# Filter spectra split by the parity of time, and attention values weighed one turn later

### What does this kernel compute?

```python
def hyena_filter_spectra(n, ffn_w_in, ffn_w_hid, ffn_b, sin_freq, ffn_w_out):
    ...
    hid = jnp.sin(sf[2] * (hid @ ffn_w_hid[1].astype(f32) + fb[2]))
    filt = (hid @ ffn_w_out.astype(f32)).reshape(n, 2, HYENA_ORDER, D_MODEL)
    ...
    filt = filt * jnp.exp(-t * deltas)[:, None, None, :]
    fwd, bwd = filt[:, 0], filt[:, 1]
    kern = jnp.concatenate([fwd, jnp.zeros_like(fwd[:1]), jnp.flip(bwd[1:], 0)], 0)
    return jnp.fft.rfft(kern, axis=0)

def hyena_mixer(h, w_in, conv_w, conv_b, ...):
    ...
    for o, gate in enumerate((x1, x2)):
        zf32 = z.astype(jnp.float32)
        conv = jnp.fft.irfft(jnp.fft.rfft(zf32, n=2 * n, axis=1) * spec[None, :, o], n=2 * n, axis=1)[:, :n]
        z = gate * (conv + zf32 * sk[o]).astype(h.dtype)
    return z @ w_out

def diff_attention(q, k, v, lam):
    ...
        s = jnp.einsum('bqhmd,bkhmd->mbhqk', q_blk, k).astype(jnp.float32) * scale
        p = jax.nn.softmax(s, axis=-1)
        a = (p[0] - lam * p[1]).astype(v.dtype)
        return jnp.einsum('bhqk,bkhe->bqhe', a, v)
```

### Which lines change?

The hidden layer's times are read with a stride of two, so that filter tile 0 holds the even times and tile 1 the odd ones. Each spectrum group then multiplies one 128x128 matrix by one tile, for the lower 128 frequencies. The four products (cosine and sine, even and odd) are stored as before; in the Hyena layer POOL makes the lower half's and the upper half's parts of them by sums and differences, and DVE waits for these. The table with the matrices for this is smaller. In the attention loop a pair's values are weighed one turn later, directly after the scores and ahead of the filter groups; the sums of squares, their root and the second clamp move by one turn.

```diff
+    low = np.arange(P)[None, :]
+    tt, kk = np.arange(N)[:, None], np.concatenate([low, N - 1 - low], 1)
     ph = (2 * kk + 1) * tt * math.pi / (2 * N)
+    split = [f((2 * low + 1) * (2 * low.T + r) * math.pi / (2 * N)) for f in (np.cos, np.sin) for r in range(2)]
...
-    return t, np.concatenate(fwd + inv + [decay], 1).astype(np.float32)
+    return t, np.concatenate(fwd + inv + split + [decay], 1).astype(np.float32)
...
+        KSUM = [view(6144 + D * o, D) for o in range(2)]
...
                 if kind == "ff":
                     ffo = piece(pe, ("ffo", 0, 0))
-                    src = (hid_sum, hid_dif)[n]
-                    x = mm(bank, src[:, i * P:i * P + P], ffo[:, o * D + hf * 512:o * D + hf * 512 + 512], True, True)
+                    src = (hid_sum, hid_dif)[n].rearrange("p (s r) -> p r s", r=2)
+                    x = mm(bank, src[:, i, :], ffo[:, o * D + hf * 512:o * D + hf * 512 + 512], True, True)
                 else:
                     if i == 0 and n == 0:
                         pe.wait_ge(filt_ready, 2 * o + hf + 1)
-                    mats = piece(pe, ("hyc", 0, 0))[:, 512 * n:512 * n + 512].rearrange("p (t n) -> p t n", n=N)
-                    src = (FS, DY)[n]
-                    for t in range(TT):
-                        x = mm(bank, mats[:, t, i * P:i * P + P], src[:, t, cols], t == 0, t == TT - 1)
+                    at = (2 * n + i) * P
+                    x = mm(bank, piece(pe, ("hyc", 0, 0))[:, at:at + P], (FS, DY)[n][:, i, cols], True, True)
...
                 for p in range(PAIRS):
                     scores(two[p])
+                    if p >= 2:
+                        weigh_pair(p - 2, two[p - 2])
                     filter_group(*FILTER_STEPS[p][0])
                     if p:
                         turn_pair(p - 1, two[p - 1])
                     filter_group(*FILTER_STEPS[p][1])
-                    if p:
-                        weigh_pair(p - 1, two[p - 1])
-                    if p == 10:
+                    if p == 11:
...
+                weigh_pair(14, two[14])
                 pe.wait_ge(diff_ready, 2)
...
-                    if p in (6, 9):
-                        b = p // 9
+                    if p in (6, 10):
+                        b = p // 10
...
-                    KR, KI = (piece(dve, ("spec", 0, o))[:, 2048 * n:2048 * n + 2048].rearrange("p (t d) -> p t d", d=D)
-                              for n in range(2))
+                    dve.wait_ge(kwhole, o + 1)
+                    quarter = ring[:, place["spec", 0, o][0], :].rearrange("p (q d) -> p q d", d=D)
+                    KR, KI = (KSUM[o], quarter[:, 0, :]), (quarter[:, 1, :], quarter[:, 2, :])
...
+            def whole_spectra(o):
+                even, odd_cos, even_sin, odd_sin = (piece(pool, ("spec", 0, o))[:, D * i:D * i + D] for i in range(4))
+                link(G.tensor_tensor(KSUM[o], even, odd_cos, ALU.add))
+                link(G.tensor_tensor(even, even, odd_cos, ALU.subtract))
+                link(G.tensor_tensor(odd_cos, even_sin, odd_sin, ALU.add))
+                G.tensor_tensor(even_sin, odd_sin, even_sin, ALU.subtract).then_inc(kwhole, 1)
...
                 gate_row(L, 0)
+                if L == 3:
+                    for o in range(2):
+                        whole_spectra(o)
...
-                    return a["hyc"]
+                    return a["hyc"][:, 0:2048] if j else a["hyc"][:, 2048:4608]
```

More of the change, by code:

```diff
@@ L150, in tables @@
     put("tnz", tnz)
-    tt, kk = np.arange(N)[:, None], np.arange(N)[None, :]
+    low = np.arange(P)[None, :]
+    tt, kk = np.arange(N)[:, None], np.concatenate([low, N - 1 - low], 1)
     ph = (2 * kk + 1) * tt * math.pi / (2 * N)
+    split = [f((2 * low + 1) * (2 * low.T + r) * math.pi / (2 * N)) for f in (np.cos, np.sin) for r in range(2)]
     fwd = [f(ph).reshape(TT, P, N).transpose(1, 0, 2).reshape(P, 512) for f in (np.cos, np.sin)]
@@ L157, in tables @@
     deltas = np.abs(np.linspace(math.log(1e-2) / 1.5, math.log(1e-2) / 0.3, D))
-    decay = np.exp(-tl * deltas[None, :]).reshape(TT, P, D).transpose(1, 0, 2).reshape(P, TT * D)
-    return t, np.concatenate(fwd + inv + [decay], 1).astype(np.float32)
+    decay = np.exp(-tl * deltas[None, :]).reshape(P, TT * D)
+    return t, np.concatenate(fwd + inv + split + [decay], 1).astype(np.float32)
 def modulation_steps():
@@ L444, in build @@
         kstored = sem("filter_spectra_stored")
+        kwhole = sem("filter_spectra_whole")
         rdiag_ready = sem("rms_diagonal_ready")
@@ L2422, in attention_block @@
                 two = pairs()
-                decay = piece(dve, ("hyc", 0, 0))[:, 2048:4096].rearrange("p (t d) -> p t d", d=D)
+                decay = piece(dve, ("hyc", 0, 0))[:, 512:2560].rearrange("p (t d) -> p t d", d=D)
                 for p in range(PAIRS):
-                    if p in (6, 9):
-                        clamp(p // 9)
+                    if p in (6, 10):
+                        clamp(p // 10)
                     for m, u in enumerate(two[p]):
@@ L2472, in hyena_block @@
                             zr = filled(dve, gr)
-                            V.tensor_tensor(SY[:, kt, sl], zr, KR[:, kt, sl], ALU.mult)
-                            emptied(V.tensor_tensor(DY[:, kt, sl], zr, KI[:, kt, sl], ALU.mult), gr)
+                            V.tensor_tensor(SY[:, kt, sl], zr, KR[kt][:, sl], ALU.mult)
+                            emptied(V.tensor_tensor(DY[:, kt, sl], zr, KI[kt][:, sl], ALU.mult), gr)
                             zs = filled(dve, gz)
-                            V.tensor_tensor(ftm[:, 0, :], zs, KI[:, kt, sl], ALU.mult)
-                            emptied(V.tensor_tensor(ftm[:, 1, :], zs, KR[:, kt, sl], ALU.mult), gz)
+                            V.tensor_tensor(ftm[:, 0, :], zs, KI[kt][:, sl], ALU.mult)
+                            emptied(V.tensor_tensor(ftm[:, 1, :], zs, KR[kt][:, sl], ALU.mult), gz)
                             wait_evicted(dve, gr)
```

### What does the profiler show before the change?

One profiled execution on the slowest core, in us unless ns is written; L12 is line 12 of the kernel. 1 busy time (PEld: TensorE's weight loads), 2 busy tenths in 40 slices (PEclk: granted clock), 3 DMA queues, 4 the chain that ended last, 5 costly groups with the idle time before them and its releaser, 6 DMA issues.

```text
span 2397.5 us, 26060 instructions
## 1 busy us (share of the span) xinstructions
PE 2289.5 (95%) x10504; PEld 1389.7 (58%) x10504; DVE 1006.1 (42%) x2156; ACT 345.5 (14%) x705; POOL 51.1 (2%) x92
## 2 busy tenths in 40 slices
PE   6999999999999999999999999988899999999988
PEld 5888688458887785477554444333387544443333
DVE  4265656767666567214744122111245532211112
ACT  2221011001221110001432111111100011111111
POOL 0100000002000000000000000000000000000000
PEclk9999999999999999999999999999999999999999
DMA  9745968856377688532059999999964299999997
GB/s 323 261 166 196 334 228 301 310 203 229 133 282 262 240 303 307 194 131 88 36 211 348 420 422 423 424 424 421 412 260 176 108 362 421 422 423 423 422 422 296
DMA packets 184613, 705.27 MB, mean 294 GB/s; under 512 B 9648, under 2 KB 19120, under 8 KB 159152
## 3 DMA queue, kind: packets, MB, share of 16 engines
q1 hardware_dynamic: 180688, 693.60, 74.3%
q0 software_dynamic: 3808, 10.00, 1.2%
HBM read 698.28 MB, written 5.28 MB: 293 GB/s over the span
## 4 chain that ended last, share of the span: by engine, by line
PE 76%; SPq 12%; DMA 6%; DVE 4%; ACT 2%; issue 1%; DVEq 0%; ACTq 0%
PE banks L626 74%; DMA ring<-in_exp_w_up_dram 6%; SPq L2636 4%; SPq L2638 3%; SPq L2684 3%; SPq L2634 2%; DMA ring<-in_w_ada_dram 1%; DVE arena L2236 1%; DVE acc L1827 0%; ACT UT L1460 0%; PE banks L1015 0%; PE banks L688 0%; DVE acc L1800 0%; ACT arena L1652 0%; PE banks L1102 0%
## 5 line engine op out<-in xcount | busy, mean ns | idle before, releaser
L626 PE MATMUL banks<-ring,arena 128*64 128x512 f32 (+2 forms) x2624 | 721.5, 590 | 30.1 <-DMA ring<-in_exp_w_up_dram 19.5
L626 PE MATMUL banks<-UT,ring 128*128 128x256 f32 (+1 forms) x3696 | 727.3, 356 | 8.9 <-ACT UT L1460 4.3
L626 PEld LDWEIGHTS banks<-UT,ring 128*128 128x128 f32 x3696 | 622.5, 192 | 86.9 <-issue 13.6
L626 PEld LDWEIGHTS banks<-ring,arena 128*64 128x64 f32 (+1 forms) x2624 | 289.0, 151 | 431.6 <-issue 392.6
L626 PE MATMUL banks<-arena 128*64 128x512 f32 (+5 forms) x1220 | 238.5, 493 | 9.9 <-DMA arena<-in_exp_w_up_dram 5.6
L1827 DVE SCALAR_TENSOR_TENSOR acc<-ring,cact,acc 128x512 f32<-128x512 f32 x280 | 212.7, 760 | 9.9
L2235 DVE TENSOR_TENSOR arena<-arena,banks 128x512 f32<-128x512 f32 x32 | 34.0, 1063 | 435.1 <-PE banks L626 435.1
L626 PEld LDWEIGHTS banks<-arena 128*64 128x64 f32 (+2 forms) x1220 | 99.9, 158 | 134.2 <-issue 109.1
L1624 ACT ACTIVATE arena<-banks 128x512 f32<-128x512 f32 (+1 forms) x96 | 65.2, 679 | 772.0 <-PE banks L626 732.8
L2243 DVE TENSOR_TENSOR arena<-banks,acc 128x512 f32<-128x512 f32 x32 | 22.2, 692 | 185.7 <-PE banks L626 185.7
L626 PE MATMUL banks<-ring,XN 128*128 128x512 f32 (+1 forms) x192 | 73.1, 540 | 2.8 <-DVE XN L2000 2.8
(11 more groups left out here) (262 smaller groups left out, 1687.5 us busy)
## 6 DMA issues: line engine op xcount, KB each, us to landing
ring<-in_exp_w_up_dram SPq DMA_DIRECT2D x40, 2048.0 KB, 25.2
ring<-in_exp_w_gate_dram SPq DMA_DIRECT2D x40, 2048.0 KB, 25.9
ring<-in_exp_w_down_dram SPq DMA_DIRECT2D x38, 2048.0 KB, 26.2
ring<-in_w_in_dram SPq DMA_DIRECT2D x26, 2048.0 KB, 14.2
ring<-in_mod_w_dram SPq DMA_DIRECT2D x24, 2048.0 KB, 9.2
ring<-in_w_ada_dram SPq DMA_DIRECT2D x20, 2048.0 KB, 8.1
ring<-in_w_up_dram SPq DMA_DIRECT2D x16, 2048.0 KB, 9.4
ring<-in_w_down_dram SPq DMA_DIRECT2D x16, 2048.0 KB, 9.5
```

The costliest lines, as they stand in the source:

```text
L626: return nc.tensor.matmul(o, lhs, rhs, start=start, stop=stop)
```

### What were the times without the change?

| | us |
|---|---|
| time, median of 3 (lowest, highest) | 2400.94 (2400.65, 2401.49) |
| the profiled execution | 2399.42, its span 2397.5 |
| PE busy | 2289.5 (95%) |
| DVE busy | 1006.1 (42%) |
| ACT busy | 345.5 (14%) |
| POOL busy | 51.1 (2%) |
| HBM traffic | 698.28 MB read, 5.28 MB written, 293 GB/s |

### What did the forecast say?

The prediction took PE to bound the third layer's attention. From 2400.9 us it took 15.2 for removed passes and added 3.5 for new waits and 0.3 for the expert stream's rougher start: 2389.5 us, range 2384.5 to 2395.

### What happened to the run time?

Faster: a run takes 0.64% less time than it did.

The changed kernel takes 2385.74 us (median of 4, 2384.42 to 2385.93) where the kernel before took 2401.22 us beside it: a ratio of 0.9936, 95% interval 0.9924 to 0.9948, 15.5 us less. The profiled execution took 2385.63 us, its span is 2383.8 us, 13.7 less than before.

A forecast was written before the change was run, and what follows sets the result against it.

The forecast's parts named there:

- PE bounds the stage, so passes that go are time that goes: Third layer's attention, 1139 to about 1240 us: PE busy at least 19 of each 20 us after the start.
- Half of the spectrum groups' passes, 15.2 us: Third layer's attention: half of 64 passes in 16 spectrum groups goes, 15.2 us, 0.95 us for each group.
- New waits of 3.5 us, because the cover of the softmax's chain gets shorter: Attention loop: maximum, exponential, reciprocal and turn get shorter cover, DVE near 90%; 3.5 us of new waits against the 15.2.
- The later weighing wins room for one wait of 2.1 us: Attention loop: weighing a pair a turn later gives the wait for ACT, 2.1 us before, more room.
- The expert stream starts earlier with PE, at a price of 0.3 us: Next layer's experts, after the attention frees ring slots: the stream's start moves with PE's saving; 0.3 us for rougher start.
- POOL's additions are off the path: Hyena layer: eight 128x1024 additions, about 2.5 us each, 20 us together, end near 1815, before DVE first reads at 1833.2.

The follow-up runs named there:

- the half-filled kernel: Spectra split, values weighed in their old place, plus one useless 256-column matmul ahead of the second spectrum group in 14 turns; 2402.63 us, ratio 1.0008.

### Why was the prediction right, and one term of it not?

The main cause of the outcome is that PE's passes which were removed are time of the path, and that the later weighing kept their place from turning into a wait. The loop of the third layer's attention fell from 91.8 to 76.5 us, the kernel from 2401.2 to 2385.7 us (ratio 0.9936). With the removed passes put back into the changed kernel it took 2399.7 us; with the spectra split but the values weighed in their old place it took 2402.4 us; with the values weighed later and nothing else changed it took 2400.0. Neither part of the change gives the gain alone. The time lies inside the range, 3.8 us below the forecast and 1.2 above the range's lower end, since the new waits that were counted in did not come, while the removed passes gave a little less than forecast.

**PE bounds the stage, so passes that go are time that goes.** Right as long as no wait stands behind them. PE was busy 86.9 of the loop's 91.8 us before and 72.8 of 76.5 after. With the split alone the same passes went and no time did.

**Half of the spectrum groups' passes, 15.2 us.** Right in kind, a little large: by the groups' busy time, 30.4 us became 16.6, which is 13.8. The pace of a pass rose from 0.475 to 0.52 us, with one matmul in a group where there had been two.

**New waits of 3.5 us, because the cover of the softmax's chain gets shorter.** This term was mis-sized. PE's idle time in the loop did not rise by 3.5 us, it fell from 4.9 to 3.7 (from the first filter pass to the router's flag, from 6.1 to 5.4), and that is the main reason why 15.5 us were gained and not 11.4. The prediction looked at the cover between a pair's scores and its transposition, where nothing waited although DVE stood at 81 to 87%. The cover that counted was the one between transposition and weighing.

**The later weighing wins room for one wait of 2.1 us.** The step was taken to be worth no more than the waits seen before, and so it is in the kernel before, where moving the weighing alone gave a ratio of 0.9999. But a wait's size before a change is not its size after it. With the split alone PE waited 9.3 us in 12 turns for ACT's copies of the transposed probabilities, which ACT makes only after the turn's second exponential; the removed 0.95 us of a spectrum group had covered most of that, and left 0.4 us of a wait to be seen. Letting ACT copy between the two exponentials, with PE's order untouched, brought that kernel from 2402.4 to 2389.8 us, and 9.8 of these 12.6 us are seen in the loop: 5.7 us less idle and 4.1 us less busy.

Most of the 4.1 us is the clock (3.4 us, an estimate from the windows at the fall): in two traces of the split alone the granted clock stood at 0.50, which is the lower level of 1.2 GHz, for some 6 us from about 1202 us, a little behind 2 us in which PE was busy 0.79. With the copies earlier it stayed at 1.00 there, the level of 2.4 GHz. The Trainium skill, "TensorE: Matmul & The Clock Gate", "What's actually happening", gives the clock two states, 1.2 GHz and 2.4 GHz. In the loop the traces show these two; one execution of the half-filled kernel had a granted clock of 0.65 in most of its 3448 us, between the two, and there the measurement decides. The same page of the Trainium skill, "A second HAM failure mode: psum-queue depth-cycling", tells of a kernel whose PE idles briefly between groups of matmuls, so often that the clock swings between the two. The traces are in line with it, as no single wait for ACT was over 1.22 us, but they do not show that such pauses alone are enough: the kernel with the copies earlier had seven of them, up to 1.1 us, and no fall.

What exactly makes the clock fall stays open. It was first put down to the idle time by itself, but with useless passes in the waits the loop's waits on ACT were 4.4 us, PE was busy 7.22 of the 8 us ahead of the fall, and it fell all the same; the kernel took 2402.6 us. With the copies earlier PE was busy 7.67 there, but only 6.88 in the 8 us before that and 6.37 later on, with no fall. In all three traces with the fall it comes during 16 passes of one column, with a wait of 0.8 to 1.2 us shortly ahead of them; the same passes behind a wait of 0.3 to 0.4 us had no fall, before the change and with the copies earlier, and waits of 1.2 us elsewhere in the loop had none either. No kernel with these passes elsewhere was run. Nor is it shown that every execution of the split alone has the fall: both traces are of executions above its median.

**The expert stream starts earlier with PE, at a price of 0.3 us.** From the flag on it was 0.3 us more, as was said, but that is luck: single executions of one kernel differ by more, and the reason is another. The stream did start earlier, but it doesn't set when the mixture ends. With useless passes of 11.4 us placed on PE behind the attention's output product, where they leave the stream's start alone, the kernel took 2399.7 us, all of the gain lost, 10.3 us of it ahead of the flag and 3.7 us late in the program, which stay unexplained; the DMA engines fell to 0.09 and 30 GB/s ahead of the mixture, since the next transfers wait for the router's flag (SP waited 24.9 us for it, 14.7 in the changed kernel). A saving on PE ahead of the mixture pays because PE arrives earlier. The mixture and all behind it took 1112.1 us before and 1112.4 after.

**POOL's additions are off the path.** Right, and well sized: eight of them at 2.36 us, 18.9 us where 20 were forecast. They end at 1791.5 us and not near 1815, as the stage is some 14 us earlier and the first four run before the second load has landed, and DVE first reads their result at 1819.5. The Trainium skill, "GPSIMD Engine Reference", "Performance versus the Vector engine", puts a two-input addition in fp32 at about twice DVE's time (a ratio of 1.96 at 2048 columns). The traces agree roughly: 2.36 us for 1024 columns, where DVE takes 0.69 us for a product over 512, a ratio of 1.7 if that is doubled.

### What carries over to other kernels?

Before work is removed from the engine that bounds a loop, look at what that work stands in front of: the instruction behind it may have been waiting for a slower engine all along, under cover, and the profile shows only what sticks out (0.4 us a turn here, 1.2 when the cover was gone). So a reordering that gains nothing by itself can be what makes a removal pay, and each half measured alone says "no use" here (0.9999 and 1.0008) where both give 0.9936. The cover has two ends: give the consumer a turn more, or let the producer do the awaited copy ahead of work that nobody waits for yet. The second alone, one of ACT's steps moved, made the split worth 9.4 us against the kernel before (ratio 0.9963).

### What did the runs show of the hardware?

- With the spectra split and the values weighed in their old place, waits of 0.4 to 1.2 us, once a turn, went with a fall of PE's granted clock to 0.50 for about 6 us, at the same place in two traces, during 16 passes of one column. It cost about 3.4 us, on top of the waiting. Filling the waits in part did not stop it.
- The changed kernel has a small fall of its own behind the loop, which the kernel before lacks: 0.97 against 1.00 over 51 us, the second stretch 0.8 us longer. The changed kernel with the removed passes put back has a larger one, 0.91 over 55.2 us.
- A pass of 256 columns in a run of 52 with the same operands has a pace of 0.22 us, where the 18 of the kernel before had 0.27.
- One execution of the half-filled kernel ran at a mean granted clock of 0.649 and took 3447.75 us, where its others took 2398.4 to 2404.0.
